# Gathering the experts' tokens with the one-hot matrix as weights, and turning the result

### Which function is being tuned?

```python
def moe_swiglu(h, router, w_gate, w_up, w_down):
    logits = (h @ router).astype(jnp.float32)
    probs = jax.nn.softmax(logits, axis=-1)
    top_p, top_i = lax.top_k(probs, TOP_K)
    top_p = top_p / jnp.sum(top_p, axis=-1, keepdims=True)
    gates = jnp.einsum('bsk,bske->bse', top_p, jax.nn.one_hot(top_i, N_EXPERTS, dtype=jnp.float32)).astype(h.dtype)
    out = jnp.zeros_like(h)
    for e in range(N_EXPERTS):
        out = out + gates[..., e:e + 1] * swiglu(h, w_gate[e], w_up[e], w_down[e])
    return out
```

### What was edited?

The one-hot matrix becomes the weights and the tokens move: `xn` is split once into `xth` and `xtl` (fp32r, in the first expert, one ScalarE and one VectorE instruction), and the gather of experts 1 to 7 (and the one behind the last expert) is eight fp32r matmuls, 512 wide, into two banks. The result has the tokens on the partitions, so ScalarE copies it to `xtok`, and TensorE turns it in eight 128x128 transposes into the banks where VectorE looked for it before. The gather now stands ahead of the last up product, the turning behind the turn of the last chunk. The first gather stays as it was. A semaphore of the first stage is merged with another.

```diff
--- before.py
+++ after.py
@@ -289,9 +289,10 @@
         g_e = Region(arena, 0, 11272)
         xg = g_e.take(KT, P)
         esil, ehr = g_e.take(2, 512), g_e.take(2, 512)
-        sel = g_e.take(TT, P)
-        g_er = Region(arenar, g_e.at, 4096)
+        xtok = g_e.take(D)
+        g_er = Region(arenar, g_e.at, 7168)
         ysb_h, ysb_l, selT = g_er.take(D), g_er.take(D), g_er.take(TT * P)
+        sel, xth, xtl = g_er.take(TT, P), g_er.take(TT, D), g_er.take(TT, D)
         prob, oh1, oh2, esc = sm.take(TT, NE), sm.take(TT, NE), sm.take(TT, NE), sm.take(TT, NE)
         gates_ext, rank_ext = sm.take(TT, NE + 1), sm.take(TT, NE + 1)
         gates, rank = gates_ext[:, :, 0:NE], rank_ext[:, :, 0:NE]
@@ -316,7 +317,6 @@
         act_chain = sem("act_chain")
         pool_chain = sem("pool_chain")
         pool_const = sem("pool_const")
-        dve_const = sem("dve_const")
         vec_tp = sem("vec_tp")
         cols_rdy = sem("cols_rdy")
         std_rdy = sem("std_rdy")
@@ -406,7 +406,8 @@
             "yd_ps", "yd_sb"))
         rt_ps, rank_ps, flag_rdy = (sem(n) for n in (
             "rt_ps", "rank_ps", "flag_rdy"))
-        sel_rdy, xg_ps, xg_sb, st_ps, st_sb = (sem(n) for n in ("sel_rdy", "xg_ps", "xg_sb", "st_ps", "st_sb"))
+        sel_rdy, xg_ps, xg_sb, st_ps, st_sb, xt_sb = (sem(n) for n in (
+            "sel_rdy", "xg_ps", "xg_sb", "st_ps", "st_sb", "xt_sb"))
         w_hi, w_lo, half_ps, x_hi, x_lo = (sem(n) for n in ("w_hi", "w_lo", "half_ps", "x_hi", "x_lo"))
         eg_act, eh_rdy, ht_ps, ht_hi, ht_lo = (sem(n) for n in ("eg_act", "eh_rdy", "ht_ps", "ht_hi", "ht_lo"))
         ey_hi, ey_lo, cmb_ps, cmb_sb = (sem(n) for n in ("ey_hi", "ey_lo", "cmb_ps", "cmb_sb"))
@@ -451,7 +452,9 @@
         duties[1].append(("tokens", 0))
         duties[2].append(("result", 0))
         duties[5].append(("gates", 0))
+        duties[12].append(("split", 0))
         duties[20].append(("select", 0))
+        duties[at_half["up", NC_E - 1, 0] + 3].append(("gathered", 0))
         for j in range(NC_E):
             g1, u1 = at_half["gate", j, 1], at_half["up", j, 1]
             duties[g1 + 3].append(("silu", j))
@@ -467,6 +470,12 @@
             s, _, cnt = where[pieces[q][:2]]
             v = slice(s * SLOT + HALF * pieces[q][2], s * SLOT + HALF * pieces[q][2] + HALF)
             return (landed[s], cnt), v
+
+        XGP = 2 + 3 * NE
+
+        def xg_turned(i, ps, at, r):
+
+            return i * 3 + (XGP * ps + 3 * at + r + 1)
 
         def used_half(i, ps, r):
 
@@ -641,7 +650,7 @@
                         m = levmask[:, lev - LEV0, :].unsqueeze(1).to_broadcast([P, 4, P])
                         pool.tensor_tensor(Am[g], mats[g], m, MUL).then_inc(am_rdy, 1)
 
-            pool.wait_ge(dve_const, 1)
+            pool.wait_ge(mask_rdy, 1)
             for i, p in enumerate(A_ORDER):
                 pool.wait_ge(a_sb, 2 * i + 2)
                 for k in range(4):
@@ -1030,6 +1039,14 @@
                         elif what == "result":
                             if not first:
                                 result(ps, i)
+                        elif what == "split":
+                            if at == 0 and ps == 0:
+                                act.activation(xth, xn[:, :, :], ACT.Copy)
+                        elif what == "gathered":
+                            for n in range(2):
+                                act.wait_ge(xg_ps, i * 3 + (XGP * ps + 3 * at + 2 + 1))
+                                last = act.activation(xtok[:, 512 * n:512 * n + 512], B[1 + 2 * n][:, :], ACT.Copy)
+                            last.then_inc(xt_sb, 1)
                         elif what == "gates":
                             act.wait_ge(st_ps, i + (at + NE * ps + 1))
                             act.activation(selT, B[3][:, 0:TT * P], ACT.Copy).then_inc(st_sb, 1)
@@ -1120,7 +1137,6 @@
                 link(dve.tensor_scalar(iota_i[:, :], xor_i[:, :], lev, None, ALU.logical_shift_right))
                 link(dve.scalar_tensor_tensor(levmask[:, lev - LEV0, :], iota_i[:, :], 1.0, tri[:, 0, :],
                                               ALU.is_equal, MUL))
-            dve.sem_inc(dve_const, 1)
 
             link(dve.tensor_copy(mw1, dist))
             link(dve.tensor_scalar(mw2, mw1, float(SEQ - 64), None, ALU.is_ge))
@@ -1741,7 +1757,7 @@
                     def duty(what, j):
                         if what == "tokens":
                             for r in range(2):
-                                dve.wait_ge(xg_ps, i * 2 + (2 * at + 2 * (NE + 1) * ps + r + 1))
+                                dve.wait_ge(xg_ps, xg_turned(i, ps, at, r))
                                 dve.tensor_tensor(xg[:, 4 * r:4 * r + 4, :],
                                                   B[1 + 2 * r][:, :].rearrange("p (k s) -> p k s", k=4),
                                                   cols[:, fw + 4 * r:fw + 4 * r + 4].unsqueeze(2).to_broadcast([P, 4, P]),
@@ -1757,6 +1773,10 @@
                         elif what == "gates":
                             if at:
                                 combine(ps, i, bass.ds(i, 1))
+                        elif what == "split":
+                            if at == 0 and ps == 0:
+                                dve.wait_ge(w_hi, 12 + 1)
+                                dve.tensor_tensor(xtl, xn[:, :, :], xth.bitcast(F32), SUB)
                         elif what == "select":
                             dve.wait_ge(st_ps, i + (at + NE * ps + 1))
                             select(bass.ds(i + (at + 1), 1) if at else slice(1, 2))
@@ -1772,7 +1792,10 @@
 
                     for r in range(PER + 1):
                         for what, j in duties[r]:
-                            duty(what, j)
+                            if what != "split":
+                                duty(what, j)
+                        if r == 13:
+                            duty("split", 0)
                         if r < PER:
                             dve.wait_ge(w_hi, i * PER + (PER * (at + NE * ps) + r + 1))
                             dve.tensor_tensor(wst[:, r % NSTAGE, 1, :], ring[:, (r % NHALF) * HALF:(r % NHALF + 1) * HALF],
@@ -1794,7 +1817,7 @@
                 dve.wait_ge(flag_rdy, 1)
                 with dve.If(dve.value_load(flag[0:1, 0:1], min_val=0, max_val=1) > 0):
                     dve.wait_ge(stored, 64)
-                    dve.wait_ge(xg_ps, 2 * (NE + 1))
+                    dve.wait_ge(xg_ps, XGP)
                     select(slice(0, 1))
                     all_experts(1)
 
@@ -2417,13 +2440,33 @@
                     pe.matmul(o, hi, wl, start=False, stop=False)
                     return pe.matmul(o, lo, wh, start=False, stop=stop)
 
-                def gather(ps, i, at):
-
-                    pe.wait_ge(sel_rdy, i + (at + (NE + 1) * ps + 1))
+                def gather_first(ps):
+
+                    pe.wait_ge(sel_rdy, (NE + 1) * ps + 1)
                     for k in range(KT):
                         for a in range(TT):
                             last = pe.matmul(B[1 + 2 * (k // 4)][:, P * (k % 4):P * (k % 4) + P],
-                                             xn[:, a, P * k:P * k + P], sel[:, a, :], start=(a == 0), stop=(a == TT - 1))
+                                             xn[:, a, P * k:P * k + P], sel[:, a, :].bitcast(F32), start=(a == 0),
+                                             stop=(a == TT - 1))
+                        if k % 4 == 3:
+                            last.then_inc(xg_ps, 1)
+
+                def gather(ps, i, at):
+
+                    pe.wait_ge(sel_rdy, i + (at + (NE + 1) * ps + 1))
+                    for n in range(2):
+                        for a in range(TT):
+                            for t, part in enumerate((xth, xtl)):
+                                last = pe.matmul(B[1 + 2 * n][:, :], sel[:, a, :], part[:, a, 512 * n:512 * n + 512],
+                                                 start=(a == 0 and t == 0), stop=(a == TT - 1 and t == 1))
+                    last.then_inc(xg_ps, 1)
+
+                def turn_gathered(ps, i, at):
+
+                    pe.wait_ge(xt_sb, i + (at + NE * ps))
+                    for k in range(KT):
+                        last = pe.transpose(B[1 + 2 * (k // 4)][:, P * (k % 4):P * (k % 4) + P],
+                                            xtok[:, P * k:P * k + P], ident[:, :])
                         if k % 4 == 3:
                             last.then_inc(xg_ps, 1)
 
@@ -2481,22 +2524,24 @@
                             if at:
                                 combine(ps, i, at - 1)
                             for a in range(TT):
-                                last = pe.transpose(B[3][:, P * a:P * a + P], sel[:, a, :], ident[:, :])
+                                last = pe.transpose(B[3][:, P * a:P * a + P], sel[:, a, :].bitcast(F32), ident[:, :])
                             last.then_inc(st_ps, 1)
                         else:
                             turn(j - 1)
```

(6 more changed lines are left out.)

### What did one profiled run look like?

The page is one execution under the profiler, slowest core; times in us unless marked ns, Lnnn a source line. Parts: engine busy times, 40 slices in busy tenths (PEclk is TensorE's granted clock), DMA queues, the critical chain, the costliest instruction groups (busy, mean ns, idle before and its releaser), DMA issues.

```text
span 1795.3 us, 22588 instructions
## 1 busy us (share of the span) xinstructions
PE 1704.0 (95%) x8728; PEld 1414.3 (79%) x8728; DVE 1306.4 (73%) x1232; ACT 967.0 (54%) x905; POOL 78.9 (4%) x92
## 2 busy tenths in 40 slices
PE   7998999999999956989999999999999999999997
PEld 3867988699988835668888888888888888888886
DVE  5587555544430677468898888898888988888985
ACT  2455221444331231157767677777677677677773
POOL 1013321000000003000000000000000000000000
PEclk9998888999999988989999999999999999999999
DMA  6410002455542310089999999999999999999992
GB/s 230 136 59 0 1 1 94 140 184 185 190 169 94 141 47 1 7 287 372 369 334 367 376 330 362 352 353 366 336 363 375 322 369 375 326 368 353 346 372 100
DMA packets 199502, 428.78 MB, mean 239 GB/s; under 512 B 10746, under 2 KB 34574, under 8 KB 199438
## 3 DMA queue, kind: packets, MB, share of 16 engines
q1 hardware_dynamic: 199438, 427.90, 66.3%
HBM read 426.82 MB, written 1.05 MB: 238 GB/s over the span
## 4 chain that ended last, share of the span: by engine, by line
PE 91%; DVE 6%; ACT 1%; issue 1%; POOL 0%; DMA 0%; SPq 0%; DVEq 0%; ACTq 0%
PE bank L2416 17%; PE bank L2418 17%; PE bank L2417 17%; PE bank L2252 5%; PE bank L2185 4%; PE bank L2186 3%; PE bank L2184 3%; PE bank L2425 2%; PE bank L1842 2%; PE bank L2015 2%; PE bank L1833 2%; PE bank L2359 2%; PE bank L2154 2%; PE bank L2461 1%; PE bank L2030 1%; PE bank L2027 1%
## 5 line engine op out<-in xcount | busy, mean ns | idle before, releaser
L1778 DVE TENSOR_TENSOR split<-ring,split 128x2048 fp32r<-128x2048 f32 x336 | 763.8, 2289 | 113.3 <-ACT split L1051 109.7
L1051 ACT ACTIVATE split<-ring 128x2048 fp32r<-128x2048 f32 x336 | 640.2, 1924 | 175.5 <-PE bank L2418 173.9
L2416 PE MATMUL bank<-split 128*128 128x512 f32 x896 | 354.4, 395 | 2.7 <-DVE split L1752 1.4
L2418 PE MATMUL bank<-split 128*128 128x512 f32 x896 | 349.6, 390 | 0.0
L2417 PE MATMUL bank<-split 128*128 128x512 f32 x896 | 348.9, 389 | 0.0
L2416 PEld LDWEIGHTS bank<-split 128*128 128x128 f32 x896 | 168.3, 188 | 36.4 <-issue 1.7
L2418 PEld LDWEIGHTS bank<-split 128*128 128x128 f32 x896 | 168.2, 188 | 35.9
L2417 PEld LDWEIGHTS bank<-split 128*128 128x128 f32 x896 | 168.5, 188 | 33.5
L2416 PE MATMUL bank<-split,ehr_ 128*128 128x512 f32 x448 | 180.3, 402 | 0.0
L2418 PE MATMUL bank<-split,ehr_ 128*128 128x512 f32 x448 | 174.9, 391 | 0.0
L2417 PE MATMUL bank<-split,ehr_ 128*128 128x512 f32 x448 | 174.6, 390 | 0.0
(11 more groups left out here) (461 smaller groups left out, 2153.3 us busy)
## 6 DMA issues: line engine op xcount, KB each, us to landing
ring<-in_od_moe_gate SPq DMA_DIRECT2D x112, 1024.0 KB, 7.0
ring<-in_od_moe_up SPq DMA_DIRECT2D x112, 1024.0 KB, 7.3
ring<-in_od_moe_down SPq DMA_DIRECT2D x112, 1024.0 KB, 6.6
ring<-in_od_w_in SPq DMA_DIRECT2D x7, 2048.0 KB, 7.8
ring<-in_ev_w_in SPq DMA_DIRECT2D x6, 2048.0 KB, 9.0
ring<-in_ev_ffn_gate SPq DMA_DIRECT2D x11, 1024.0 KB, 5.4
ring<-in_ev_ffn_up SPq DMA_DIRECT2D x11, 1024.0 KB, 7.9
ring<-in_ev_ffn_down SPq DMA_DIRECT2D x5, 2048.0 KB, 7.9
```

Source lines behind the costliest of these rows:

```text
L1051: act.activation(wst[:, r % NSTAGE, 0, :], ring[:, (r % NHALF) * HALF:(r % NHALF + 1) * HALF], ACT.Copy).then_inc(w_hi, 1)
L1778: dve.tensor_tensor(wst[:, r % NSTAGE, 1, :], ring[:, (r % NHALF) * HALF:(r % NHALF + 1) * HALF], wst[:, r % NSTAGE, 0, :].bitcast(F32), S ...
L2416: pe.matmul(o, hi, wh, start=start, stop=False)
L2418: return pe.matmul(o, lo, wh, start=False, stop=stop)
```

### What were the times without the change?

| what | value |
|---|---|
| time, median of 3 (lowest to highest) | 1800.96 us (1800.35 to 1801.52) |
| profiled execution, its own time / its span | 1797.01 us / 1795.3 us |
| TensorE busy (matmul) | 1704.0 us, 95% |
| TensorE busy in 1035 to 1159 us (one expert) | 124.00 of 124.00 us |
| VectorE busy in 1035 to 1159 us | 109.91 us |
| ScalarE busy in 1035 to 1159 us | 89.15 us |
| granted TensorE clock in 1035 to 1159 us | 1.00 |
| gather, all nine: matmul records, one | x288, 275 ns |

### What was predicted before the run?

TensorE was taken to have hardly a gap in the expert stage, but to wait for VectorE after the change. About 7 us, 0.3 us and some 1 us more led to 1808.5 us, 8 times in 10 between 1799 and 1813.

### Did it help?

The edit cost 0.54% of the run time.

| | before | after |
|---|---|---|
| median of 20 runs (lowest to highest) | 1800.42 us (1788.69 to 1818.64) | 1809.89 us (1797.6 to 1823.8) |
| ratio, 95% interval | | 1.0054 [1.0031, 1.0077] |
| profiled execution, own time / span | 1797.01 / 1795.3 us | 1823.8 / 1822.1 us |
| first expert product at | 788.26 us | 805.91 us |
| from there to the end of VectorE's last instruction | 998.7 us | 1007.9 us |

A forecast was written before the change was run, and what follows sets the result against it.

The forecast's parts named there:

- The forecast's own terms: Expert stage: about 7 us over seven expert changes, 0.3 us at the last expert, some 1 us in the first.
- TensorE's own work falls by 0.8 us for each gather: End of an expert: old gather 3.49 us, new gather 1.83 plus turns 0.86; 0.8 us less for each of eight gathers.
- 2.4 us from the turn of the last chunk to the last down product: The product waits for VectorE's low part of chunk 6, ending 2.33 us after the turn's start; 2.4 instead of 3.92 us.
- The second half of the next expert waits until 11.4 us after the turn: VectorE ends that half's split 11.36 us after the turn; TensorE could come at 10.65 and waits until 11.4.
- 1.0 to 1.1 us for each of seven changes: Expert change: the early gather's 1.83 us together with the waits behind the turn cost this much more, about 7 us in all.
- No later slack gives it back: Behind each of seven expert changes: no later slack was seen to return the loss of about 7 us.
- 0.3 us at the last expert: Last expert: turn to product 2.4 instead of 3.92 us, with 1.83 us paid earlier, so 0.3 us lost.
- Some 1 us once in the first expert: First expert: VectorE makes the tokens' low part, 2.29 us, which costs some 1 us once.
- The strongest other way: Gather's pause before the last up product lets both engines get ahead, no waits: 1794.5 us; faster by over 0.2% had 0.15.

### Why was the prediction right?

The main cause: the change took the gather's 3.49 us out of a place where most of them were free and put 1.93 us into a place where nearly all are paid. Behind the turn of an expert's last chunk TensorE cannot start the last down product before VectorE has made the low part of that chunk, nor the second half of the next expert's gate product before VectorE has split its weights. VectorE has these about 2.3 and 11.4 us after the turn, by a chain of its own and ScalarE's work that begins at the turn. Before the change TensorE came to that second half 12.2 us after the turn, 0.8 us behind VectorE; after it, TensorE waits 0.98 us at the first place and 0.51 us at the second. So the change costs 1.69 us ahead of that turn and wins only 0.62 us behind it, 1.07 us for each of seven expert changes. With only the old gather's place changed the stretch from the first expert product to the end took 1022.1 us instead of 998.7; with the turning doubled it took 1008.3 us against 1007.9; with 14 of the 16 products of the old gather left out at its old place (eight times 3.05 us, 24 us) only 6.4 us were gained; with most of the new gather left out at the new place 13.4 us were gained. These show that the place decides how much of TensorE's work is paid. The form saves 1.7 us a change where both forms stand at the early place (29.2 and 27.5 us, at full clock), which is less than the 2.8 us that the place costs the old form (29.2 instead of 26.4).

Point by point, the forecast first:

- 1808.5 us, range 1799 to 1813: measured 1809.89 us, at a ratio of 1.0054 [1.0031, 1.0077]. The forecast's own terms (7, 0.3 and 1 us) add up to 8.3 us, which on 1800.96 us would be 1809.3; it was set 0.8 us below that.
- TensorE's own work falls by 0.8 us for each gather, 3.49 us less 1.83 for the new gather and 0.86 for the turning: by the rows 3.49 less 1.93 and 0.87, some 0.7 us. It decides nothing, since the old gather's work was mostly hidden and so is the turning's.
- 2.4 us from the turn of the last chunk to the last down product: 2.46 us, and 2.46 us too with the old gather moved away, with it cut to two products and with the turning doubled. With most of the new gather left out it was 2.78 us, so this one distance depends a little on TensorE's pace before the turn.
- The second half of the next expert waits until 11.4 us after the turn: 11.41 us. In every expert change of every kernel measured VectorE ended its split 11.35 to 11.39 us after the turn.
- 1.0 to 1.1 us for each of seven changes, as 1.83 us paid early less 0.77 us won behind the turn, about 7 us in all: the stretch from the turn of chunk 5 to combine grew from 26.43 to 27.50 us at the seventh, and by 7.4 us over all seven. Here luck helped: the early gather cost 1.69 us and not 1.83, and the stretch behind the turn won 0.62 us and not 0.77, because the half behind the wait took 2.90 us instead of 2.73. The two errors cancel.
- No later slack gives it back: from combine to the next turn of chunk 5 it is 97.65 us before and 97.62 us after; the six such stretches and the one up to the last expert together won 0.3 us.
- 0.3 us at the last expert: 23.17 us became 23.44.
- Some 1 us once in the first expert, where the tokens are split: the way from the first product to the turn of chunk 5 grew from 103.27 to 104.59 us, 1.3 us. VectorE's rows there show the cause, the tokens' low part (L1779) ahead of a weight split:

```profile
841.06 2.29 DVE L1779 TENSOR_TENSOR arenar<-xn,arenar 128x2048 fp32r<-128x2048 f32 x1
843.26 2.28 DVE L1801 TENSOR_TENSOR split<-ring,split 128x2048 fp32r<-128x2048 f32 x1
```

and TensorE's timeline the wait that it makes:

```profile
845.61 0.50 PE L2439 MATMUL bank<-split 128*128 128x512 f32 x1 [1.07 <-DVE split L1801]
```

- The sum of the traces from the first expert product on is 7.40 + 1.32 + 0.26 - 0.34 + 0.57 = 9.21 us. The last term, behind the last combine's start, was not forecast: that combine ran at a lower clock in the profiled execution of the changed kernel (0.54 from 1810 to 1814 us), which another execution need not repeat. Without it the expert stage lost 8.6 us, where the terms forecast 8.3.
- The 790 us ahead of the experts were put at nothing. In six profiled executions they took 788.3 to 805.9 us, at different granted clocks, so that the medians differ by so nearly the forecast is in part chance.
- The strongest other way, that the early gather gives ScalarE and VectorE a lead and the waits don't arise, did not come true. With most of the early gather left out VectorE's low part came 0.3 us later, so there is a small lead, but the chain to the second half begins at the turn itself and cannot use it: both waits together were 1.50 us without and 1.49 us with the early gather, and the stage fell by 13.4 us without it.

The copy of the gathered tokens on ScalarE (0.6 us each, two a gather) was not taken out by itself. ScalarE stood idle for 0.73 us behind it, and the stretch from turn to turn in which it lies grew by 1.69 us, less than eight matmuls at 0.23 us, so the traces give no sign that it costs.

What stays open is the part ahead of the experts. All three executions with the changed instructions had a lower clock from 82 to 96 us (0.63 to 0.76) and were some 3.6 us later than the three others at a copy of ScalarE's right behind it; the others had 1.00 there. Whether the change brings that about or chance does is not shown.

### What carries over to other kernels?

An engine that is busy for 124 of 124 us can still have free places: look where its helpers' next results end, counted from the instruction that they all wait for, and price a shortened instruction by the slack that remains there and not by its own duration. Work that has to be done anyway belongs behind such an instruction, where the engine would otherwise wait; the cheaper form is worth little if it has to leave that place. The quickest test of a place is to put useless work into it, or to take the work out and see how much of it comes back.

### What did the runs show of the hardware?

A short wait can be dearer than its length. With the old gather ahead of the last up product TensorE waited 1.86 us behind the turn of each expert's last chunk, and in three of seven expert changes the granted clock was then near half (0.53) for about 3.5 us: matmuls of 512 columns followed each other at 0.43 us (1174.90, 1175.33, 1175.75) instead of 0.23, and the change took 0.8 us longer. In the other four the clock stayed, with the same wait. The waits of up to 1.4 us in the other kernels were never followed by such a fall at an expert change. Ahead of the last combine TensorE waited 2.01 us in all six profiled executions, and in three of them the clock fell during the eight matmuls of that combine. Between the first expert product and the last combine no other fall is on record. The Trainium skill, "TensorE: Matmul & The Clock Gate", section "HAM oscillation — how this bites in real kernels", describes a loop in which a wait for DMA of some 3 to 5 us between bursts of matmuls brings the clock down before every burst. The trace agrees that a wait can bring it down, and differs in two things: a wait of 1.86 us was enough here, and only in three of seven cases.

The fp32r form of the gather was as cheap as the weight products: eight 512-wide matmuls took 1.93 us to the next start, 0.24 us each, where sixteen fp32 products of 128 columns took 3.49 us, 0.22 us each.
